# Placing the fold's 84 parts behind the chunks of each head's first twelve tiles

## The edit

The function `parts_at(p)` says which parts follow chunk p. Before, the 84 parts are spread evenly over chunks 10 to 155, one to every 1.74 chunks. After, a list holds the chunks from 10 on that belong to the first twelve tiles of a head, 86 in number (14 in head 0, 24 in each other head), and the parts are spread over that list, so nearly every one of these chunks has a part and the 16 chunks of a head's last four tiles have none. The order of the parts and what each does stay as they are; the assignment of banks follows from the new order.

```diff
     folded = [part for part in parts if part[0] in "FV"]
     total = first(N)
 
+    short = [first(n) + k for n in range(N) for k in range(chunks(n % NT)) if n % NT < 12 and first(n) + k >= FIRST]
+
     def parts_at(p):
 
-        return [part for n, part in enumerate(parts) if FIRST + n * (total - FIRST - 4) // len(parts) == p]
+        return [part for n, part in enumerate(parts) if short[n * len(short) // len(parts)] == p]
```

## The computation

```python
def block(args):                       # differential attention, 128 queries
    qb, t0 = args
    t = t0 + jnp.arange(Q_BLOCK)
    dist = (t[:, None] - pos[None, :]).astype(jnp.float32)
    s = jnp.einsum('bhmqd,bhmkd->bhmqk', qb, k).astype(jnp.float32) * scale
    s = s - slopes[None, :, None, None, None] * dist
    s = jnp.where(dist >= 0, s, -jnp.inf)
    p = jax.nn.softmax(s, axis=-1)
    attn = p[:, :, 0] - lam * p[:, :, 1]
    return jnp.einsum('bhqk,bhkd->bhqd', attn.astype(v.dtype), v)
...
q = (h @ w_cq).reshape(b_, s_, CROSS_HEADS, CROSS_DH)        # cross-attention
k, v = jnp.split(mem_n @ w_ckv, 2, axis=-1)
s = jnp.einsum('bshd,bmhd->bhsm', q, k).astype(jnp.float32) * (CROSS_DH ** -0.5)
p = jax.nn.softmax(s, axis=-1).astype(v.dtype)
o = jnp.einsum('bhsm,bmhd->bshd', p, v).reshape(b_, s_, D_MODEL)
return o @ w_co
```

## The kernel as it stood

| | before |
|---|---|
| median of 3 runs | 2884.12 us |
| profiled execution | 2884.46 us |
| its span | 2882.4 us |
| TensorE busy | 2516.5 us (87%) |
| VectorE busy | 1212.8 us (42%) |
| ScalarE busy | 973.8 us (34%) |
| GpSimd busy | 429.3 us (15%) |
| mean DMA rate | 143 GB/s |

### Profiler output for the unedited kernel

One profiled execution on the slowest core, in us unless ns is written; L12 is line 12 of the kernel. 1 busy time (PEld: TensorE's weight loads), 2 busy tenths in 40 slices (PEclk: granted clock), 3 DMA queues, 4 the chain that ended last, 5 costly groups with the idle time before them and its releaser, 6 DMA issues. The chain is left out here.

```text
span 2882.4 us, 40495 instructions
## 1 busy us (share of the span) xinstructions
PE 2516.5 (87%) x14176; PEld 2099.5 (73%) x14176; DVE 1212.8 (42%) x2171; ACT 973.8 (34%) x1801; POOL 429.3 (15%) x714
## 2 busy tenths in 40 slices
PE   7999789998697988887995999995799999999950
PEld 6888688887586766556884888884688888888840
DVE  4222233333554657563211333334455554545432
ACT  4222221121553556553001222221244443434332
POOL 1000011111313132211000000000121222122232
PEclk9999899999798989998997999997799999999975
DMA  6333334443513142235534221223365776566357
GB/s 203 145 125 117 141 140 149 164 161 100 198 50 112 57 139 67 100 106 194 209 118 162 88 87 58 87 81 124 123 203 170 233 233 203 176 198 225 101 112 259
DMA packets 202276, 412.06 MB, mean 143 GB/s; under 512 B 18448, under 2 KB 96560, under 8 KB 200240
## 3 DMA queue, kind: packets, MB, share of 16 engines
q1 hardware_dynamic: 186320, 352.83, 35.1%
q0 software_dynamic: 13536, 49.29, 7.1%
q10 hardware_dynamic: 2304, 8.39, 0.7%
HBM read 276.77 MB, written 133.69 MB: 142 GB/s over the span
## 5 line engine op out<-in xcount | busy, mean ns | idle before, releaser
L2348 PE MATMUL exp_gups<-exp_wh,exp_xT 128*128 128x512 f32 x624 | 250.8, 402 | 4.8 <-DVE exp_wl L2300 3.5
L2349 PE MATMUL exp_gups<-exp_wl,exp_xT 128*128 128x512 f32 x624 | 247.2, 396 | 0.0
L2350 PE MATMUL exp_gups<-exp_wh,exp_xT 128*128 128x512 f32 x624 | 247.1, 396 | 0.0
L2300 DVE TENSOR_TENSOR exp_wl<-raw,exp_wh 128x1024 fp32r<-128x1024 f32 x192 | 220.9, 1220 | 20.4 <-ACT exp_wh L2253 19.3
L844 PE MATMUL mid_job<-hts,mid_w 128*128 128x256 f32 x1536 | 192.0, 283 | 18.0 <-POOLq L645 10.0
L844 PEld LDWEIGHTS mid_job<-hts,mid_w 128*128 128x128 f32 x1536 | 185.3, 190 | 21.0 <-DVE mid_w L737 10.5
L1593 PE MATMUL cross_sc<-wqk,cross_hT 128*128 128x512 f32 x768 | 185.3, 401 | 2.0 <-DVE cross_hT L1762 2.0
L445 PE MATMUL front_job<-front_w,hts 128*128 128x512 f32 x768 | 184.8, 398 | 1.8 <-DVE hts L355 1.4
L2253 ACT ACTIVATE exp_wh<-raw 128x1024 fp32r<-128x1024 f32 x192 | 185.5, 1053 | 1.4 <-issue 0.4
L1593 PE MATMUL cross_acc<-cross_wvo,cross_pT 128*128 128x512 f32 x768 | 179.5, 393 | 0.0
L1593 PEld LDWEIGHTS cross_sc<-wqk,cross_hT 128*128 128x128 f32 x768 | 145.8, 192 | 35.5 <-DVE cross_hT L1762 2.4
(11 more groups left out here) (309 smaller groups left out, 4392.7 us busy)
## 6 DMA issues: line engine op xcount, KB each, us to landing
raw<-in_w_e_gate SPq DMA_DIRECT2D x16, 2048.0 KB, 13.3
raw<-in_w_e_up SPq DMA_DIRECT2D x16, 2048.0 KB, 18.1
raw<-in_w_e_down SPq DMA_DIRECT2D x16, 2048.0 KB, 9.0
hl<-hts SPq DMA_DIRECT2D x8, 2048.0 KB, 10.4
hts<-hl SPq DMA_DIRECT2D x7, 2048.0 KB, 10.6
front_xin<-in_x SPq DMA_DIRECT2D x16, 512.0 KB, 5.5
hi_d<-mid_qk_hi SPq DMA_DIRECT2D x32, 256.0 KB, 3.6
lo_d<-mid_qk_lo SPq DMA_DIRECT2D x32, 256.0 KB, 4.0
```

Of the source, the lines that this page charges most:

```text
L2300: dve.tensor_tensor(wl[:, cols], raw[:, cols], wh[:, cols].bitcast(F32), ALU.subtract).then_inc(s[name], 1)
L2348: pe.matmul(dst, left[:, 0, k, :], wh[:, cols], start=first, stop=False)
L2349: pe.matmul(dst, left[:, 0, k, :], wl[:, cols], start=False, stop=False)
L2350: return pe.matmul(dst, left[:, 1, k, :], wh[:, cols], start=False, stop=last)
```

## A guess before measuring

The prediction took TensorE as the limit in the long tiles, with VectorE close behind once parts leave. It set 18 us won against about 27 lost and predicted 2893 us, range 2862 to 2925.

## On the chip

Slower: a run takes 0.56% more time than it did.

The changed kernel takes 2902.19 us (median of 7 runs, 2897.41 to 2906.51) against 2884.12 us (7 runs, 2881.39 to 2891.96): a ratio of 1.0056, 95% interval 1.0042 to 1.007. The forecast was 2893 us with a range of 2862 to 2925.

What follows compares the result with a forecast made beforehand.

Steps and rivals of the forecast that it cites:

- The long tiles: Four longest tiles of a head: shed up to 18 us TensorE work, VectorE close behind, 9 to 12 us won per head.
- Idle time of the short tiles as room for parts: Short tiles: take on the same 18 us a head, hiding some in 36.6 us of join waits; net about 4 us.
- The bank wait: F and V parts, alternating with turns over two PSUM banks: each waits about 0.7 us for VectorE; 32 parts, 22 us.
- The head load: Weight chunks behind head 2's 5 MB load: K part's 7.6 us wait grows about 9 us; F stores, a few.
- 18 us won: Sweep: the predicted total gain, about 4 us a head and 6 in head 0, which also loses three parts.
- 27 us lost: Sweep: the predicted total loss, about 27 us, from two new waits, for PSUM banks and for queued transfers.

## Review

### Why the kernel became slower, and where the forecast was right and wrong

**The main cause.** The change puts 8 more of the fold's 84 parts into tiles 4 to 7 of the heads (25 instead of 17), and those tiles take 171.6 instead of 141.8 us. A part there uses the PSUM bank of the part before it. ScalarE empties that bank only behind the result of an earlier tile, for which it waits on weighing that TensorE does after the next chunk's scores. TensorE then stands idle for up to 3.4 us ahead of an F, V or Q part and up to 2.0 us ahead of a K part, and it often runs the part at half clock. In a further run of each kernel ScalarE's result was moved behind the copy of the tile's first part, and nothing else changed: with the changed places of the parts tiles 4 to 7 then took 131.2 us and the kernel 2864.8 us, with the places of before 116.0 us and 2855.6 us. The distance between the two placements fell from 18.1 to 9.3 us, that in tiles 4 to 7 from 29.8 to 15.2 us. So this wait is about half of the loss. The change as a whole loses only with the added parts in tiles 0 to 7: a kernel that left those tiles as before and put a part at every chunk of tiles 8 to 11, with 13 parts left in the longest tiles, took 2885.8 us, the time of before.

**The 29.8 us, taken apart.** The eight parts more are K, F and V parts, each about 1.9 us of TensorE work at full clock, so eight are 15.2 us (an estimate from the F part's 1.89 us in the timeline). Idle time of TensorE in tiles 4 to 7 rose by 9.9 us, from 42.9 to 52.8: 5.2 us in waits for the bank (21.3 to 26.5 us, heads 1 to 3), 1.4 us for a weight chunk, 3.2 us for joins. The busy time rose by 4.7 us more than the parts' work; 61.0 us of these tiles stood at half clock before, 82.3 us after. The sum is 15.2 + 9.9 + 4.7 = 29.8 us. With ScalarE's result moved in both kernels the difference in these tiles is 15.2 us, no more than the work alone; with the head load moved to a later tile as well it is 18.2 us.

**The long tiles: right in the number, partly by luck.** I counted 9 to 12 us won per head when the four longest tiles carry no part: up to 18 us less work, of which VectorE, at 2.3 us a chunk close behind TensorE, would let only part be won. Measured: 219.1 to 177.6 us, 10.4 us a head. But the work was less than I took it for. I priced every part at the 2.0 us of a V part; nine of the 33 that left are Q parts of 0.60 us, and head 3 lost six parts and not nine. TensorE's busy time in these tiles fell by 46.4 us, 11.6 us a head, and its idle time rose by only 4.9 us in all four heads. VectorE did come close: in head 1 the four tiles take 39.1 us for 16 chunks, 2.44 us each, with VectorE busy for 30.98 us and TensorE for 32.29 us. Before and after:

```profile
956.80:1006.90 50.10, 44.70 (x337) 36.44 (x336) 30.55 (x86) 27.17 (x53) 7.82 (x16) 0.97 0.20 59
...
963.60:1002.70 39.10, 32.29 (x249) 24.83 (x248) 30.98 (x89) 25.67 (x46) 7.97 (x16) 1.00 0.08 23
```

**Idle time of the short tiles as room for parts: wrong.** I took TensorE's waits for joins as time that a part could fill, for a net gain of 4 us a head. They stayed (before and after, 760 to 1300 us: total us, times, longest):

```profile
PE diff_tps L1379 <- DVE diff_pr L1297: 43.6, 45, 3.0
...
PE diff_tps L1381 <- DVE diff_pr L1299: 42.8, 34, 7.0
```

The first twelve tiles grew by 58.2 us, more than the 41.5 us that the long ones gave back. Of the 42.9 us of idleness in tiles 4 to 7 before, 21.3 us were waits of the parts for their bank and 7.6 us a wait for a weight chunk, so more parts brought more of it. Nor did the room appear once those waits were small: with ScalarE's result and the head load moved in both kernels, the changed places made tiles 0 to 11 48.5 us longer and the longest tiles 45.0 us shorter, for about 52 us of parts' work moved (an estimate: 24 parts of 1.9 to 2.0 us and nine of 0.60 us).

**The bank wait: right in kind, wrong in where it comes from and in what the change adds.** I saw that a part behind every chunk takes the bank of the part before it, and counted 0.7 us for each of the 32 F and V parts, 22 us, as if the kernel before had none of this wait. Its F and V parts already waited for 7.5 + 5.5 + 3.1 = 16.1 us; in the changed kernel they wait for 9.9 + 7.9 + 3.1 = 20.9 us. Before and after, 760 to 1300 us (L1417 and L1419 are the F parts, L1423 and L1425 the V parts):

```profile
PE diff_tps L1417 <- issue: 7.5, 4, 3.2
PE diff_tps L1423 <- issue: 5.5, 4, 2.5
PE diff_tps L1423 <- ACT diff_f_hi L1238: 3.1, 1, 3.1
...
PE diff_tps L1419 <- issue: 9.9, 7, 3.3
PE diff_tps L1425 <- issue: 7.9, 9, 3.4
PE diff_tps L1425 <- ACT diff_f_hi L1240: 3.1, 1, 3.1
```

So the total that I forecast was there, but only 4.8 us of it are new. The small wait of about 0.7 us is there too: in tiles 8 to 11 of heads 2 and 3 twelve F and V parts wait for 7.2 us, none for more than 0.9 us, and K parts in heads 0 and 1 do not wait (1.3 and 0.0 us idle). The costly waits are of another kind. They come from ScalarE's queue, last 2.3 to 3.4 us ahead of F, V and Q parts in the changed kernel, fall in tiles 4 to 7, where a new tile starts every second chunk, and hit K parts as well, for up to 2.0 us. Their share of the loss was about 9 us by the medians.

**The head load: wrong as a cause of the difference.** I expected the wait of a K part behind the next head's load (5 MB, on the same queue as the weight chunks) to grow from 7.6 us by about 9 us, and F stores to suffer. It grew to 9.0 us. Moving that load to a later tile, with ScalarE's result moved already, gained 17.7 us with the changed places and 17.4 us with those of before: a cost of both kernels alike.

**The clock: left out.** The forecast has no term for it. After 3.17 us of idleness the eight matmuls of an F part take 3.75 us instead of 1.89 us; in head 3's tiles 4 to 7 the granted clock went from 0.91 to 0.77, and the time at half clock in the sweep from 91.1 to 110.4 us. The Trainium skill, TensorE: Matmul & The Clock Gate, section "Part 1: The HAM clock gate", says that the clock depends on how busy the array has been lately and has two states. The rows agree: half speed follows the waits, and in the changed kernel with ScalarE's result moved, where the bank waits of this stretch are gone or under 1 us, its clock is 1.00.

The forecast of 2893 us was a sum of 18 us won and 27 us lost. As I stated them, the terms of the loss, 22 us and about 9 us and a few more, make over 31 us and not 27. The sweep shows 41.5 us back from the longest tiles and 58.2 us more in the others, 16.7 us in all. The direction held, and the time fell within the range, but it did so by terms that offset one another: the hiding of parts in idle time failed, the bank wait was counted whole where only its growth mattered and its costly form was missed, and the head load does not belong to the difference.

**Open.** With ScalarE's result and the head load moved in both kernels, the changed places stand 8.9 us behind by the medians, 4.8 us in the profiled executions and 3.5 us in their sweeps. Whether moving 33 parts from the longest tiles to the others costs anything by itself is not resolved by these runs.

### What to carry to other kernels

Before filling an engine's idle time with other work (filler), look at what ends that idleness: a wait of the filler itself, or for a buffer that it uses, can grow with more of it, as here from 21.3 to 26.5 us in tiles 4 to 7. When work alternates over two banks, ask in which queue the instruction stands that empties a bank, and what that queue waits for ahead of it; here moving one ScalarE result behind one copy in every tile was worth 28.6 us in the kernel before, while neither placement tried gained anything.

### What the runs showed that was not expected

ScalarE is busy for only 34% of the span, and yet the order of two of its instructions, a copy that is ready and a result that must wait, was worth 28.6 of 2884 us. A short wait on TensorE can cost more than its length: after 3.2 us of idleness the next 1.9 us of work took 3.75 us. And moving two 5 MB loads by seven tiles, with ScalarE's result moved already, gave 17.4 us to the kernel with the old places, whose transfers averaged only 106 GB/s from 722 to 1330 us before any move, since weight chunks queued behind them: one K part waited 13.8 us with ScalarE's result moved alone and not at all with the loads moved as well.
